# Expert weights: one 2 MB transfer per matrix instead of two halves

## The chip, the cores and the metric

The kernel runs on one core of a Trainium2 chip. The metric is the device time of one execution in microseconds. Three runs of the kernel before gave 1461.25, 1454.38 and 1459.13 us; the median is 1459.13 us.

## The reference

One encoder layer over 512 tokens of width 1024, all in float32: four token mixers, a cross-attention over 256 memory tokens, and then a mixture of experts. Only the last part is touched:

```
e_prob over 32 experts in 4 groups; each token goes to its 2 best experts of one group
hid = silu(xb @ w1[e]) * (xb @ w3[e])      # xb: the rows of expert e, w1 and w3: 1024 x 512
y   = hid @ w2[e]                          # w2: 512 x 1024
out = sum over a token's experts of weight * y ; x += out ; x = RMSNorm(x)
```

Each of w1[e], w3[e] and w2[e] is 2 MB (2,097,152 bytes), so an expert is 6 MB and all 32 are 201 MB. Every expert is loaded whatever the routing.

## The kernel before, in words

The mixers and the cross-attention come first and end at about 852 us of the span; the routing block follows, until about 896 us. Then comes the block of the experts, and last a short block that gathers the results, adds and normalizes.

**The expert block.** Experts are handled in order, 64 rows each. Five engines run their own programs, tied by semaphores:

- SyncE (SP) issues the weight loads. A matrix lies in DRAM so that each of the 128 partitions has one contiguous run of 16 KB of it. A piece is half of that run: 8 KB per partition, 1 MB in all. An expert is six pieces, loaded in the order W1A, W3A, W1B, W3B, W2A, W2B (line 1458). There are 18 slots of 1 MB, three experts deep. The twelve pieces of experts 0 and 1 are issued in the routing block already (line 1496), the six of expert 2 at the start of the expert block (line 1755). After that `ring` (line 1760) issues piece n of expert e as soon as piece n of expert e-3 has been used; SP takes them strictly in order, so a piece whose slot is free waits behind one whose slot is not.
- TensorE (PE) runs, for each expert q: `up(q)`, the transposes of the rows of q+1 (`turn_rows`), the transposes of the hidden values of q-1 (`turn_hidden`), `down(q-1)`. `up` is two halves: each half waits for its pieces of w1 and w3, multiplies (16 matmuls in the trace, line 1736), and its last matmul of each piece releases the piece's slot. `down` does the same with the two halves of w2 (line 1746). The slot semaphore is `s_used`.
- ScalarE copies results out of PSUM and takes the tanh; VectorE forms the hidden product; GpSimd (POOL) fetches the rows of an expert with an indirect DMA from `xn_scratch` two experts ahead (line 1793) and stores the results with another into `ys_scratch` (line 1800).

**The extra pass in the middle.** An expert with more than 64 rows needs a second pass. The passes stand between expert 15 and expert 16; the number is known only at run time, and in these inputs it is one. The steps: after `down(15)` the results are stored, POOL reads the job, loads a list of row numbers (`ibl`, line 1824), VectorE makes indices, POOL gathers the rows (`xo`, line 1829), and PE runs up and down on them in the slots of expert 13, which SP has refilled (line 1778). When this pass is over, PE raises `o_xo`. SP has issued the loads of experts 16 and 17 before, but waits for `o_xo` (line 1782) before it issues expert 18 and the others, since expert 18 takes the slots of the extra pass.

Of the kernel before, what the change touches and what calls it, by code (L numbers as in the profile page):

```python
# [92 lines left out]
def trunk(nc, a, out):  # L93
    stack = ExitStack()
    with stack:
# [1352 lines left out]
        PIECES, PW = 6, KD * FF // 2  # L1448
# [9 lines left out]
        W1A, W3A, W1B, W3B, W2A, W2B = range(PIECES)  # L1458

        def load_piece(sp, j, n, e):  # L1460
            src, h = (w13v[n % 2], n // 2) if n < 4 else (w2v, n - 4)
            sp.dma_start(raw[j][:], src[bass.ds(e, 1), :, h * PW:(h + 1) * PW].rearrange("o p f -> p (o f)")
                         ).then_inc(s_raw[j], 16)
# [209 lines left out]
        with ExitStack() as c:  # L1673
# [68 lines left out]
            def down_half(half, o, b, j):  # L1742
                for kk in range(2):
                    k = half * 2 + kk
                    for h, lo in ((0, 0), (1, FIRST)):
                        m = nc.tensor.matmul(ps_y[o][lo:lo + FIRST, :], hT[b][:, k * FIRST:(k + 1) * FIRST],  # L1746
                                             raw[j][:, kk * D + h * FF:kk * D + (h + 1) * FF],
# [6 lines left out]
            def _(sp):  # L1754
# [15 lines left out]
                with sp.If(n > 0):  # L1770
                    for n_ in range(PIECES):
                        consumed(sp, MID - DEEP, n_)
                    with sp.Fori(0, n) as r:
                        e = sp.value_load(jobs_dram[0:1, bass.ds(r * 4 + 1, 1)], min_val=0, max_val=EXPERTS - 1)
                        sp.wait_ge(o_xo, r + 1)
                        for n_ in range(PIECES):
                            src, h = (w13v[n_ % 2], n_ // 2) if n_ < 4 else (w2v, n_ - 4)
                            sp.dma_start(raw[OVER + n_][:], src[bass.ds(e, 1), :, h * PW:(h + 1) * PW].rearrange(
                                "o p f -> p (o f)")).then_inc(o_raw[n_], 16)
# [69 lines left out]
            def _(pe):  # L1849
# [43 lines left out]
                with pe.If(n > 0):  # L1893
                    pe.wait_ge(s_yo, MID)
                    with pe.Fori(0, n) as r:
# [13 lines left out]
                        for half, n_ in enumerate((W2A, W2B)):  # L1909
                            pe.wait_ge(o_raw[n_], r * 16 + 16)  # L1910
                            m = down_half(half, 0, 0, OVER + n_)
# [7 lines left out]
            def _(act):  # L1919
                def rows_in(q):  # L1920
                    act.wait_ge(s_tx, q + 1)
                    consumed(act, q - 2, W3B)
                    nc.scalar.copy(xT[q % 2][:], ps_x[:]).then_inc(s_xT, 1)  # L1923

                def hidden_in(q):
                    act.wait_ge(s_ht, q + 1)
                    consumed(act, q - 2, W2B)
                    nc.scalar.copy(hT[q % 2][:], ps_h[:]).then_inc(s_hT, 1)  # L1928

                def halves(q):  # L1930
                    consumed(act, q, W1B)
                    wait(act, s_hd, q)
                    nc.scalar.activation(tn[:], ps_u[q % 2][0:FIRST, :], ACT.Tanh, scale=0.5).then_inc(s_tn, 1)  # L1933
                    consumed(act, q, W3B)
                    nc.scalar.copy(h3[:], ps_u[q % 2][FIRST:P, :]).then_inc(s_h3, 1)

                def y_copy(q):
                    consumed(act, q, W2B)
# [246 lines left out]
```

## Time and profile before

| | |
|---|---|
| median of three runs | 1459.13 us |
| the profiled execution, own time | 1456.94 us |
| its span, first to last instruction | 1455.3 us |
| TensorE, mean granted clock | 0.958 of 2.4 GHz |
| PE busy | 1252.1 us, 86% of the span |
| weight loads `w_raw<-in_w` | 198 of 1024 KB, median 27.3 us from issue to landing |
| DMA packets | 50471, 301.55 MB |

198 loads are 33 times six pieces: 32 experts and the extra pass. In the rows further down, times in a timeline are from the span's start; "L1736" is a line of the kernel; text in brackets is how long the engine was idle before the row, and what ended it. A merged timeline row (x16) gives its first start and its busy time. A clock of 1.00 is 2.4 GHz, 0.50 is 1.2 GHz. "DMA share" is the mean busy share of the 16 DMA engines and can pass 1 a little. "To landing" is from the issue of a transfer to the semaphore that tells that it is in.

### The profile page before, as it was taken

Reading aid. Unit: us, or ns where it says so; the run is one execution under the profiler, and the core shown is the slowest. Engines: PE = TensorE matmul, PEld = TensorE weight load, DVE = VectorE, ACT = ScalarE, POOL = GpSimd, SP = SyncE. Lnnn points to the kernel's source line nnn. Section 1 sums busy time; section 2 is a strip of 40 time slices with the busy share of each in tenths; the row PEclk is TensorE's granted clock in tenths of the full one; section 3 lists DMA queues with packets and bytes.
Section 4 is the critical chain, followed back from the end, with each engine's and each line's share of the span. In section 5 each row is a group of like instructions: output and inputs, shape, how many; then the busy total and the mean of one; then the engine's idle time right before and its main releaser. Section 6 shows DMA issues by size and latency. Waiting matters only on the chain. (4 is left out here: it accounts for less than half of the span.)

```text
span 1455.3 us, 15532 instructions
## 1 busy us (share of the span) xinstructions
PE 1252.1 (86%) x6254; PEld 836.4 (57%) x6254; DVE 537.6 (37%) x996; ACT 388.1 (27%) x640; POOL 92.3 (6%) x118
## 2 busy tenths in 40 slices
PE   6999999999999998999998863998777489887780
PEld 5887887788678776888886642333333133333330
DVE  4334443566867459345365534110010001100004
ACT  5232222323542442243243221121111012111112
POOL 1000000000000000000000003111111101111100
PEclk9999999999999999999999986999999789999995
DMA  7222113112112222422331059999999989999975
GB/s 276 94 85 80 62 50 109 52 58 88 44 66 87 88 71 79 166 89 95 116 116 59 29 198 357 337 403 405 417 417 410 419 328 401 405 416 407 412 308 190
DMA packets 50471, 301.55 MB, mean 207 GB/s; under 512 B 8882, under 2 KB 9282, under 8 KB 20320
## 3 DMA queue, kind: packets, MB, share of 16 engines
q1 hardware_dynamic: 41792, 281.06, 50.0%
q0 software_dynamic: 8080, 17.41, 3.6%
q10 hardware_dynamic: 528, 2.10, 0.4%
q8 instruction: 50, 0.82, 0.2%
q14 instruction: 21, 0.17, 0.0%
HBM read 296.50 MB, written 12.93 MB: 213 GB/s over the span
## 5 line engine op out<-in xcount | busy, mean ns | idle before, releaser
L1736 PE MATMUL e_u<-w_raw,xT 128*64 128x512 f32 x1056 | 247.0, 614 | 57.9 <-DMA w_raw<-in_w 54.5
L1736 PEld LDWEIGHTS e_u<-w_raw,xT 128*64 128x64 f32 x1056 | 82.1, 141 | 217.5 <-issue 213.2
L1996 DVE SCALAR_TENSOR_TENSOR tn<-tn,e_u 64x512 f32<-64x512 f32 x32 | 21.7, 679 | 429.4 <-ACT tn L1933 429.4
L286 DVE TENSOR_TENSOR s_lo<-s_raw,s_hi 128x2048 fp32r<-128x2048 f32 (+1 forms) x68 | 138.4, 2035 | 33.5 <-ACT s_hi L281 32.9
L281 ACT CAST s_hi<-s_raw 128x2048 fp32r<-128x2048 f32 (+1 forms) x68 | 115.8, 1703 | 120.2 <-PE pz L495 43.3
L1746 PE MATMUL e_y<-w_raw,hidT 128*64 128x512 f32 x528 | 122.3, 606 | 15.4 <-ACT hidT L1928 15.0
L511 PE MATMUL pz<-hT_hi,s_hi 128*128 128x512 f32 x256 | 103.7, 405 | 10.0 <-DVE s_lo L286 10.0
L495 PE MATMUL pz<-hT_hi,s_hi 128*128 128x512 f32 x256 | 104.4, 408 | 0.0
L511 PE MATMUL pz<-hT_hi,s_lo 128*128 128x512 f32 x256 | 100.9, 394 | 0.0
L511 PE MATMUL pz<-hT_lo,s_hi 128*128 128x512 f32 x256 | 100.9, 394 | 0.0
L1923 ACT COPY xT<-e_x 128x512 f32<-128x512 f32 x32 | 18.7, 585 | 306.4 <-PE e_x L1721 306.4
L495 PE MATMUL pz<-hT_lo,s_hi 128*128 128x512 f32 x256 | 100.0, 391 | 0.0
L495 PE MATMUL pz<-hT_hi,s_lo 128*128 128x512 f32 x256 | 99.9, 390 | 0.0
L1746 PEld LDWEIGHTS e_y<-w_raw,hidT 128*64 128x64 f32 x528 | 35.4, 138 | 77.6 <-issue 57.6
L488 PE MATMUL pz<-s_hi,hT_hi 128*128 128x256 f32 x256 | 74.4, 291 | 0.0
L488 PE MATMUL pz<-s_lo,hT_hi 128*128 128x256 f32 x256 | 72.4, 283 | 0.0
L488 PE MATMUL pz<-s_hi,hT_lo 128*128 128x256 f32 x256 | 72.3, 283 | 0.0
L527 PE MATMUL pz<-zR,s_hi 128*128 128x512 f32 x192 | 63.0, 389 | 0.0
L511 PEld LDWEIGHTS pz<-hT_hi,s_hi 128*128 128x128 f32 x256 | 48.7, 190 | 22.5 <-DVE s_lo L286 11.7
L1800 POOL DMA_INDIRECT ys_scratch<-yo,idy x32 | 32.0, 1001 | 387.5 <-ACT yo L1940 387.5
L495 PEld LDWEIGHTS pz<-hT_hi,s_hi 128*128 128x128 f32 x256 | 48.3, 189 | 12.7 <-issue 3.9
L511 PEld LDWEIGHTS pz<-hT_hi,s_lo 128*128 128x128 f32 x256 | 49.0, 191 | 10.9 <-issue 1.0
(355 smaller groups left out, 1924.3 us busy)
## 6 DMA issues: line engine op xcount, KB each, us to landing
w_raw<-in_w SPq DMA_DIRECT2D x198, 1024.0 KB, 27.3
s_raw<-in_w_mix SPq DMA_DIRECT2D x30, 1024.0 KB, 4.8
s_raw<-in_w_gb SPq DMA_DIRECT2D x32, 768.0 KB, 4.3
s_raw<-in_w_out_pieces SPq DMA_DIRECT2D x4, 1024.0 KB, 4.8
yk<-ys_scratch SPq DMA_DIRECT2D x8, 512.0 KB, 8.7
x_sb<-in_x SPq DMA_DIRECT2D x4, 512.0 KB, 4.8
rel_bias<-in_rel_tiles POOLq DMA_DIRECT2D x8, 256.0 KB, 3.1
decay<-in_decay POOLq DMA_DIRECT2D x8, 256.0 KB, 4.6
```

The source lines that it names most:

```text
L281: nc.scalar.copy(w_hi[n % 2][:, 0:w], w_raw[n % 2][:, 0:w]).then_inc(w_himade, 1)
L286: nc.vector.tensor_tensor(w_lo[n % 2][:, 0:w], w_raw[n % 2][:, 0:w], w_hi[n % 2][:, 0:w].bitcast(F32), ALU.subtract).then_inc(w_split, 1)
L488: last = nc.tensor.matmul(pz[j][:, half * CW:(half + 1) * CW], hp[:, k, at:at + P], wp, start=(k == 0 and m == 0), stop=(k == KD - 1 and m ...
L495: last = nc.tensor.matmul(pz[j][:], wp, hp, start=(k == 0 and m == 0), stop=(k == KD - 1 and m == 2))
L511: last = nc.tensor.matmul(pz[0][:], wp, hp, start=(k == 0 and m == 0), stop=(k == KD - 1 and m == 2))
L527: last = nc.tensor.matmul(pz[1][:], wp, yp[:, k, :], start=(k == 0 and m == 0), stop=(k == KB - 1 and m == 2))
L1736: m = nc.tensor.matmul(ps_u[o][lo:lo + FIRST, :], xT[b][:, k * FIRST:(k + 1) * FIRST], raw[j][:, kk * FF:(kk + 1) * FF], start=k == 0, sto ...
L1746: m = nc.tensor.matmul(ps_y[o][lo:lo + FIRST, :], hT[b][:, k * FIRST:(k + 1) * FIRST], raw[j][:, kk * D + h * FF:kk * D + (h + 1) * FF], s ...
L1800: pool.indirect_dma_start(ys_halves, bass.IndirectOffsetOnAxis(idy[:, q:q + 1], 0), yo[b][:], None, bounds_check=last_y, oob_is_err=False) ...
L1923: nc.scalar.copy(xT[q % 2][:], ps_x[:]).then_inc(s_xT, 1)
L1996: nc.vector.scalar_tensor_tensor(tn[:], tn[:], 1.0, ps_u[b][0:FIRST, :], ALU.add, ALU.mult).then_inc(s_hm, 1)
```

## The change

The number of pieces falls from six to three and their size doubles. A transfer is now a whole matrix, 16 KB contiguous per partition. The ring has nine slots of 2 MB instead of 18 of 1 MB; memory and depth (three experts) stay; the order of the loads is W1, W3, W2. `up` waits for all of W1 and all of W3, then runs its 32 matmuls; both slots are released at its end. `down` waits for all of W2 and releases it at its end. ScalarE's waits name W1, W3, W2 in place of the second halves. The extra pass is changed in the same way. Arithmetic and its order over k stay the same.

```diff
-        PIECES, PW = 6, KD * FF // 2
+        PIECES, PW = 3, KD * FF
...
-        W1A, W3A, W1B, W3B, W2A, W2B = range(PIECES)
+        W1, W3, W2 = range(PIECES)
...
         def load_piece(sp, j, n, e):
-            src, h = (w13v[n % 2], n // 2) if n < 4 else (w2v, n - 4)
-            sp.dma_start(raw[j][:], src[bass.ds(e, 1), :, h * PW:(h + 1) * PW].rearrange("o p f -> p (o f)")
-                         ).then_inc(s_raw[j], 16)
+            src = w2v if n == W2 else w13v[n]
+            sp.dma_start(raw[j][:], src[bass.ds(e, 1), :, :].rearrange("o p f -> p (o f)")).then_inc(s_raw[j], 16)
...
-            def up_half(half, o, b, j1, j3):
+            def up_products(o, b, j1, j3):
                 done = []
-                for kk in range(4):
-                    k = half * 4 + kk
+                for k in range(KD):
                     for j, lo in ((j1, 0), (j3, FIRST)):
                         m = nc.tensor.matmul(ps_u[o][lo:lo + FIRST, :], xT[b][:, k * FIRST:(k + 1) * FIRST],
-                                             raw[j][:, kk * FF:(kk + 1) * FF], start=k == 0, stop=k == KD - 1)
-                        if kk == 3:
+                                             raw[j][:, k * FF:(k + 1) * FF], start=k == 0, stop=k == KD - 1)
+                        if k == KD - 1:
                             done.append(m)
...
                 def up(q):
                     pe.wait_ge(s_xT, q + 1)
                     wait(pe, s_hd, q - 1)
-                    for half, (n1, n3) in enumerate(((W1A, W3A), (W1B, W3B))):
-                        landed(pe, q, n1)
-                        landed(pe, q, n3)
-                        m1, m3 = up_half(half, q % 2, q % 2, slot(q, n1), slot(q, n3))
-                        m1.then_inc(s_used[slot(q, n1)], 1)
-                        m3.then_inc(s_used[slot(q, n3)], 1)
+                    landed(pe, q, W1)
+                    landed(pe, q, W3)
+                    m1, m3 = up_products(q % 2, q % 2, slot(q, W1), slot(q, W3))
+                    m1.then_inc(s_used[slot(q, W1)], 1)
+                    m3.then_inc(s_used[slot(q, W3)], 1)
...
                 def down(q):
                     pe.wait_ge(s_hT, q + 1)
                     wait(pe, s_yo, q - 1)
-                    for half, n in enumerate((W2A, W2B)):
-                        landed(pe, q, n)
-                        down_half(half, q % 2, q % 2, slot(q, n)).then_inc(s_used[slot(q, n)], 1)
+                    landed(pe, q, W2)
+                    down_products(q % 2, q % 2, slot(q, W2)).then_inc(s_used[slot(q, W2)], 1)
...
-                        for half, (n1, n3) in enumerate(((W1A, W3A), (W1B, W3B))):
-                            for n_ in (n1, n3):
-                                pe.wait_ge(o_raw[n_], r * 16 + 16)
-                            m1, m3 = up_half(half, 0, 0, OVER + n1, OVER + n3)
+                        pe.wait_ge(o_raw[W1], r * 16 + 16)
+                        pe.wait_ge(o_raw[W3], r * 16 + 16)
+                        m1, m3 = up_products(0, 0, OVER + W1, OVER + W3)
...
                 def halves(q):
-                    consumed(act, q, W1B)
+                    consumed(act, q, W1)
                     wait(act, s_hd, q)
...
-                    consumed(act, q, W3B)
+                    consumed(act, q, W3)
```

## Rows read from the trace of the kernel before

**Rows 1.** The page, second part: the span in 40 equal slices.
```profile
DMA  7222113112112222422331059999999989999975
GB/s 276 94 85 80 62 50 109 52 58 88 44 66 87 88 71 79 166 89 95 116 116 59 29 198 357 337 403 405 417 417 410 419 328 401 405 416 407 412 308 190
```

**Rows 2.** Waits, 860 to 1456 us: engine, line, releaser, total, times, longest.
```profile
PE e_u L1736 <- DMA w_raw<-in_w: 54.5, 38, 2.0
```

**Rows 3.** Timeline of PE in the steady stretch, a little more than one expert.
```profile
1048.93 3.65 PE L1736 MATMUL e_u<-w_raw,xT 128*64 128x512 f32 x16 [1.71 <-DMA w_raw<-in_w]
1052.51 1.09 PE L1721 MATMUL e_x<-ident,xs 64*128 64x64 f32 x8
...
1054.56 3.65 PE L1746 MATMUL e_y<-w_raw,hidT 128*64 128x512 f32 x16 [0.47 <-ACT hidT L1928]
1059.59 3.65 PE L1736 MATMUL e_u<-w_raw,xT 128*64 128x512 f32 x16 [1.38 <-DMA w_raw<-in_w]
1064.87 3.65 PE L1736 MATMUL e_u<-w_raw,xT 128*64 128x512 f32 x16 [1.62 <-DMA w_raw<-in_w]
```

**Rows 4.** Timeline of PE: an `up` whose weights are all there already.
```profile
1205.88 7.04 PE L1736 MATMUL e_u<-w_raw,xT 128*64 128x512 f32 x32
```

**Rows 5.** Timelines of PE and SP, the end of the expert block.
```profile
1391.39 3.65 PE L1736 MATMUL e_u<-w_raw,xT 128*64 128x512 f32 x16 [1.47 <-DMA w_raw<-in_w]
...
1406.22 3.65 PE L1736 MATMUL e_u<-w_raw,xT 128*64 128x512 f32 x16 [1.31 <-DMA w_raw<-in_w]
1409.80 0.69 PE L1727 MATMUL e_h<-ident,hd 64*128 64x64 f32 x4
...
1429.35 0.81 SPq L2040 DMA_DIRECT2D yk<-ys_scratch  x2
```

**Rows 6.** Timelines of PE and SP around the extra pass.
```profile
1112.19 3.65 PE L1736 MATMUL e_u<-w_raw,xT 128*64 128x512 f32 x16 [1.54 <-DMA w_raw<-in_w]
...
1123.49 5.35 PE L1736 MATMUL e_u<-w_raw,xT 128*64 128x512 f32 x16 [2.02 <-DMA w_raw<-in_w]
1129.11 3.65 PE L1736 MATMUL e_u<-w_raw,xT 128*64 128x512 f32 x16 [0.26 <-DMA w_raw<-in_w]
...
1161.13 1.11 PE L1721 MATMUL e_x<-ident,xo 64*128 64x64 f32 x8 [18.89 <-DMA xo<-xn_scratch,ibx]
...
1180.81 3.12 SPq L1462 DMA_DIRECT2D w_raw<-in_w  x6
```

**Rows 7.** Stretches: busy us (x) PE, PEld, DVE, ACT, POOL; PEclk, DMA share, GB/s.
```profile
1124.00:1128.00 4.00, 4.00 (x14) 1.51 (x12) 0.00 (x0) 0.00 (x0) 0.63 (x1) 0.59 0.99 405
1176.00:1180.00 4.00, 4.00 (x12) 0.98 (x8) 0.00 (x0) 0.00 (x0) 0.00 (x0) 0.58 0.18 76
1396.00:1400.00 4.00, 3.53 (x19) 1.47 (x20) 1.36 (x2) 1.92 (x4) 0.00 (x0) 1.00 1.01 426
1436.00:1438.00 2.00, 0.00 (x0) 0.00 (x0) 0.15 (x1) 1.98 (x3) 0.00 (x0) 0.50 1.02 404
1438.00:1440.00 2.00, 0.00 (x0) 0.00 (x0) 1.79 (x2) 0.31 (x2) 0.00 (x0) 0.50 1.02 418
1440.00:1442.00 2.00, 0.00 (x0) 0.00 (x0) 1.97 (x3) 1.15 (x2) 0.00 (x0) 0.50 1.03 422
```

**Rows 8.** DMA issues, by stretch: `ibl`, `xo`, the last store.
```profile
ibl<-list_scratch POOLq DMA_DIRECT2D x2, 0.2 KB, 5.0
xo<-xn_scratch,ibx POOLq DMA_INDIRECT x1, 6.3
ys_scratch<-yo,idy POOLq DMA_INDIRECT x1, 2.3
```

**Rows 9.** Timeline of SP and landing time: the first loads of expert 3.
```profile
913.85 0.34 SPq L1462 DMA_DIRECT2D w_raw<-in_w  x1
...
930.00 2.04 SPq L1462 DMA_DIRECT2D w_raw<-in_w  x2
...
w_raw<-in_w SPq DMA_DIRECT2D x1, 1024.0 KB, 13.8
```

More of the change, by code:

```diff
@@ L1729, in hidden_turned, with down_products @@
                 return last
-            def up_half(half, o, b, j1, j3):
+            def up_products(o, b, j1, j3):
                 done = []
-                for kk in range(4):
-                    k = half * 4 + kk
+                for k in range(KD):
                     for j, lo in ((j1, 0), (j3, FIRST)):
                         m = nc.tensor.matmul(ps_u[o][lo:lo + FIRST, :], xT[b][:, k * FIRST:(k + 1) * FIRST],
-                                             raw[j][:, kk * FF:(kk + 1) * FF], start=k == 0, stop=k == KD - 1)
-                        if kk == 3:
+                                             raw[j][:, k * FF:(k + 1) * FF], start=k == 0, stop=k == KD - 1)
+                        if k == KD - 1:
                             done.append(m)
                 return done
-            def down_half(half, o, b, j):
-                for kk in range(2):
-                    k = half * 2 + kk
+            def down_products(o, b, j):
+                for k in range(KF):
                     for h, lo in ((0, 0), (1, FIRST)):
                         m = nc.tensor.matmul(ps_y[o][lo:lo + FIRST, :], hT[b][:, k * FIRST:(k + 1) * FIRST],
-                                             raw[j][:, kk * D + h * FF:kk * D + (h + 1) * FF],
+                                             raw[j][:, k * D + h * FF:k * D + (h + 1) * FF],
                                              start=k == 0, stop=k == KF - 1)
@@ L1776, in _ @@
                         for n_ in range(PIECES):
-                            src, h = (w13v[n_ % 2], n_ // 2) if n_ < 4 else (w2v, n_ - 4)
-                            sp.dma_start(raw[OVER + n_][:], src[bass.ds(e, 1), :, h * PW:(h + 1) * PW].rearrange(
-                                "o p f -> p (o f)")).then_inc(o_raw[n_], 16)
+                            src = w2v if n_ == W2 else w13v[n_]
+                            sp.dma_start(raw[OVER + n_][:], src[bass.ds(e, 1), :, :].rearrange("o p f -> p (o f)")).then_inc(o_raw[n_], 16)
                     sp.nop()
@@ L1908, in _ @@
                         pe.wait_ge(o_hT, r + 1)
-                        for half, n_ in enumerate((W2A, W2B)):
-                            pe.wait_ge(o_raw[n_], r * 16 + 16)
-                            m = down_half(half, 0, 0, OVER + n_)
+                        pe.wait_ge(o_raw[W2], r * 16 + 16)
+                        m = down_products(0, 0, OVER + W2)
                         m.then_inc(o_dn, 1)
@@ L1921, in rows_in @@
                     act.wait_ge(s_tx, q + 1)
-                    consumed(act, q - 2, W3B)
+                    consumed(act, q - 2, W3)
                     nc.scalar.copy(xT[q % 2][:], ps_x[:]).then_inc(s_xT, 1)
@@ L1926, in hidden_in @@
                     act.wait_ge(s_ht, q + 1)
-                    consumed(act, q - 2, W2B)
+                    consumed(act, q - 2, W2)
                     nc.scalar.copy(hT[q % 2][:], ps_h[:]).then_inc(s_hT, 1)
                 def halves(q):
-                    consumed(act, q, W1B)
+                    consumed(act, q, W1)
                     wait(act, s_hd, q)
                     nc.scalar.activation(tn[:], ps_u[q % 2][0:FIRST, :], ACT.Tanh, scale=0.5).then_inc(s_tn, 1)
-                    consumed(act, q, W3B)
+                    consumed(act, q, W3)
                     nc.scalar.copy(h3[:], ps_u[q % 2][FIRST:P, :]).then_inc(s_h3, 1)
                 def y_copy(q):
-                    consumed(act, q, W2B)
+                    consumed(act, q, W2)
                     wait(act, s_ys[q % 2], 16 * (q // 2))
```

## The prediction

> **What bounds the kernel now.** I read the 40 slices first. From slice 25 on the DMA engines are at 9 tenths, with one dent in slice 33 and a fall in the last two, and the rate stands near 410 GB/s [rows 1]. Next the waits: PE waits for weights 38 times, 54.5 us in all [rows 2]. The timeline shows where: in each expert both halves of `up` wait for a landing, 1.71 and 1.38 us in the one shown, and `down` waits only 0.47 us for a copy [rows 3]. One expert takes 1064.87 - 1048.93 = 15.9 us. So the block of experts is paced by the DMA engines, and PE has some 3 us to spare in each. Two places are not paced by them. At the end, after the last wait for weights at 1406.22 us, PE's own chain runs down to the block's end, and the next block starts at 1429.35 [rows 5]. In the middle, the extra pass hangs on a serial chain that starts at `up(15)` (last wait 1129.11) and ends when SP may issue again, at 1180.81 [rows 6]; the DMA engines are nearly out of work before that (share 0.18, 76 GB/s at 1176 to 1180) [rows 7]. So three things set the end: the DMA rate up to 1129, the chain from 1129 to 1181, the DMA rate again up to 1406; then the tail.
>
> **Step A, the tail: +3.4 us.** The bytes are in the same order (4 MB of w1 and w3, then w2), so the last of w3 of expert 31 lands when its half W3B landed before, about 1406.2 [rows 5]. Before, half of `up` had been done by then and 3.65 us of matmuls were left. After, all of it starts there: 7.04 us [rows 4]. 7.04 - 3.65 = 3.39 us. Everything behind it (`turn_hidden(30)`, `down(30)`, `turn_hidden(31)`, `down(31)`, copy, store, block end) is one chain with no spare wait that could swallow it: PE goes on at 1409.80 without idle time [rows 5]. The merge of W2A and W2B adds nothing here, since w2 of expert 31 has landed before `down(31)`: it is 5 us of transfer behind w3, and `down(31)` comes over 9 us behind it.
>
> **Step B, the extra pass: +3.4 us.** Expert 15 is the same case: `up(15)` had half its work done when its second half's wait ended at 1129.11 [rows 6], so the chain to 1180.81 starts 3.39 us late. The DMA engines can't cover it, as they already run dry before SP's issue. The pass itself (weights landed long before its rows at 1161.13 [rows 6]) gains and loses nothing.
>
> **Step C, TensorE's clock: +2.5 us.** The first half of `up(15)` took 5.35 us in place of 3.65, after 2.02 us of waiting [rows 6], with a granted clock of 0.59 over 1124 to 1128 [rows 7]: part of it ran at 1.2 GHz. Waits of up to 1.71 us didn't do that [rows 3]. The change turns the two waits of an expert into one. In the steady stretch: `up` from 1048.93, 7.0 us; transposes and copy 1054.56 - 1052.51 = 2.05; `down` 3.65; PE is done at 1061.6 and waits until 1064.87, 3.2 us [rows 3, 4]. So I expect the drop often, at +1.7 us (5.35 - 3.65) for an `up`. Inside the steady stretch it is free: 12.7 + 1.7 = 14.4 us is still under 15.9, and the wait behind it is short again. It costs where PE's chain counts. Expert 15: `up(14)` from 1112.19, so `down(13)` ends about 1124.9 and the wait is 4.2 us [rows 6]: I take 1.7. Expert 31: from 1391.39 likewise 1404.1, a wait of 2.1 us [rows 5]: I take half, 0.8. Ends: 0 and 3.4.
>
> A rule speaks against the change here. The Trainium skill ("TensorE: Matmul & The Clock Gate", section "HAM oscillation — how this bites in real kernels") says that a kernel whose matmul bursts are separated by long waits for DMA falls back to the slow clock in every round. The row agrees with it for one wait of 2.02 us.
>
> **Step D, small transfers behind longer rows: +2.0 us.** The chain of the extra pass holds two small POOL transfers that run beside the full weight queue: `ibl` 5.0 us and `xo` 6.3 us, where the last result store, with no weights beside it, takes 2.3 [rows 8]. If the excess, 2.7 + 4.0 = 6.7 us, is time spent behind weight rows, it grows with the row's length, at most to double: +6.7. If it is anything else: 0. Nothing makes them shorter. The two rows differ by 1.3 us although one moves bytes and the other kilobytes, which looks more like a fixed delay than like taking turns; I take 2.0.
>
> **Step E, the start of the ring: +0.5 us.** Expert 3 now waits for the whole of `up(0)`: issue at 913.85 + 3.4 = 917.2. The queue covers that. W1A of expert 3 was issued at 913.85 and landed 13.8 us later, at 927.6 [rows 9]; one piece takes 1.0486 MB / 426 GB/s = 2.46 us [rows 7], so its bytes started about 925.2 and the engines were busy with older work until then. The four pieces of W1 and W3 last until 935.0. W2 is then issued whole when `down(0)` has used all of it, about 1.7 us after the half at 930.00 [rows 9], with 2.3 us to land something small: 934.0, a cover of 1 us. A late first gather (step D's excess again) would open a hole, at most 5 us; I take 0.5. In the steady stretch the cover is large: when w3 of q lands, 12.6 MB are still queued (w2 of q, all of q+1, w1 and w3 of q+2), and the next issue is 12.7 us later, when 7.6 MB are left, 18 us of work.
>
> **Step F, the transfers themselves: -2.7 us.** A row of 16 KB is not in the trace. Weights in 8 KB rows run at 426 GB/s with no small transfer beside them; the reload of the results in 4 KB rows runs at 418 and 422 [rows 7]. By 16 engines: 8192 x 16 / 426 = 307.7 ns a row, 4096 x 16 / 420 = 156.0 ns; twice the second less the first is a fixed 4.3 ns per row. An expert has 6 x 8 = 48 rows per engine and will have 24: 24 x 4.3 = 0.10 us saved. The DMA-paced parts hold 12.7 experts (w1 of 3 to w3 of 15) and 13.7 (18 to 31): 26.3 x 0.10 = 2.7 us. Ends from the neighbouring rows: with 404 GB/s for 4 KB the fixed part is 16.7 ns and the gain 10.5; with 405 for 8 KB (beside a gather) and 422 for 4 KB it is -13 ns, a loss of 8.2 [rows 7].
>
> The Trainium skill ("DMA: Bandwidth & Descriptors", section "Why small descriptors are slow (HBM only)") gives about 3 cycles per packet beside one per 32 bytes. That would be 256 + 3 against half of 512 + 3, an estimate of 0.6% or 2.3 us by that page. The rows above agree.
>
> SP's halved issues and PE's fewer waits stand beside transfers that take longer, and cost and save nothing.
>
> **Sum.** 3.4 + 3.4 + 2.5 + 2.0 + 0.5 - 2.7 = +9.1 us on the profiled execution's own 1456.94 us: 1466.0. That execution lies 2.2 us under the median of 1459.13; on the median the forecast is 1468 us. With every term at its low end 6.8 - 10.5 = -3.7 (1455); at its high end 6.8 + 3.4 + 6.7 + 5 + 8.2 = +30 (1489).
>
> **Rivals.**
> 1. *Only the bare exposure.* Clock and small transfers take no notice (C, D and E zero): 6.8 - 2.7 = +4.1, 1463 us. For it: most waits of PE so far left the clock alone, and `ibl` with a few bytes has nearly the delay of `xo`. Against it: the drop at 1123.49 after only 2.02 us.
> 2. *Faster: the fixed price of a row is larger.* One mechanism in the DMA engines, over 26.3 x 24 = 631 rows per engine saved. With C, D and E as forecast it decides the sign at (9.1 + 2.7) / 631 = 18.7 ns a row, and takes 0.5% off at 30 ns; then 1452 us. For it: the slowest reload slice gives 16.7. Against it: the two slices beside that one give 3 to 6.
> 3. *The slow clock in every round becomes the bound.* With a single wait per expert PE stays at 1.2 GHz through `up` and `down`: 12.7 us becomes about twice as much, 25 against 15.9, +9 for each of 26 experts: about 1700 us. This is the rule cited under step C taken to its end. Against it: the drop at 1123.49 was over by the next half, which took 3.65 again [rows 6], and an `up` that is 1.7 us longer shortens the very wait that caused it.
>
> **How the numbers follow.** Forecast 0.50, rival 1 0.38, rival 2 0.08, rival 3 0.04. A change under 0.5% (7.3 us) can't be told from none here. Slower than that: most of the forecast (0.42), rival 3 (0.04) and a little of rival 1 (0.04): 0.50. Faster by more: 0.06, the larger part of rival 2. The rest, 0.44, is within. The range 1457 to 1480 leaves out rival 3, nearly all of rival 2 below and the high ends of D, E and F taken together above.
>
> **What would show it.** In the profile after: 99 weight loads of 2048 KB; one wait of about 3 us per expert ahead of 32 matmuls, and some of these at 8.7 us in place of 7.0 (C); the last wait for weights followed by a full `up`, and some 26.5 us from it to the next block's first load in place of 1429.35 - 1406.22 = 23.1 (A); the same distance in the middle, 51.7 us before, at 55 or more (B, C, D), with `ibl` and `xo` at about 6 and 7.3 (D); clean slices at 428 to 429 GB/s (F). I am wrong if the distance between landings changes by more than 2%, if the middle's chain doesn't shift, or if SP's queue runs empty in the steady stretch.

## The result and the profile after

The changed kernel took 1477.2 us (median of 4 runs, 1473.15 to 1481.28) where the kernel before took 1459.48 (4 runs, 1454.38 to 1461.25). The ratio is 1.0127, with a 95% interval of 1.0089 to 1.0165 (so in brackets from here on): slower by some 18 us. A second set on another occasion, in which the kernel before had 1460.17, gave 1478.62, ratio 1.0113 (1.0090 to 1.0136). The forecast of 1468 had the direction and its range held the time, but it had only half of the loss. The profiled execution of the changed kernel took 1473.15 us, with a span of 1471.5.

The slices of the changed kernel, from the page (each is 36.8 us here; before: [rows 1]):

```profile
DMA  7222112202122212323322069999999969999964
GB/s 277 89 94 72 65 58 93 79 30 86 44 81 82 96 65 86 143 98 111 114 93 80 1 272 336 347 407 406 414 419 393 428 244 396 407 416 413 407 268 188
```

The shape is the old one: nine tenths of DMA work from slice 25 on. The dent in the middle, slice 33, went from 328 to 244 GB/s. Away from the middle and the end (slices 26 to 30 and 34 to 38) no slice differs by more than 10 GB/s. Here are the steady stretch and the middle of the two kernels, as stretches (columns as in [rows 7]; the last three are TensorE's granted clock, DMA share and GB/s). The changed kernel:

```profile
1000.00:1100.00 100.00, 81.35 (x376) 32.54 (x372) 9.40 (x14) 16.08 (x32) 12.13 (x13) 0.95 1.01 415
1136.00:1256.00 120.00, 88.07 (x412) 33.97 (x410) 9.97 (x17) 17.39 (x34) 12.90 (x14) 0.87 0.90 357
1184.00:1188.00 4.00, 1.47 (x8) 0.55 (x4) 1.36 (x2) 1.45 (x3) 0.00 (x0) 1.00 0.00 0
1188.00:1192.00 4.00, 3.65 (x16) 1.06 (x16) 0.00 (x0) 0.25 (x2) 0.00 (x0) 1.00 0.00 0
1260.00:1380.00 120.00, 98.66 (x444) 39.44 (x442) 9.54 (x14) 17.56 (x35) 13.68 (x15) 0.91 1.01 411
```

The kernel before, the same stretches:

```profile
1000.00:1100.00 100.00, 78.49 (x377) 31.52 (x378) 8.18 (x12) 15.05 (x30) 11.68 (x12) 1.00 1.01 413
1136.00:1256.00 120.00, 91.90 (x434) 35.89 (x432) 9.97 (x17) 18.46 (x36) 14.85 (x16) 0.89 0.96 382
1260.00:1380.00 120.00, 95.42 (x456) 38.25 (x452) 9.53 (x14) 17.56 (x35) 13.62 (x14) 0.99 1.01 412
```

Rows of 16 KB move 415 and 411 GB/s where rows of 8 KB moved 413 and 412; in a second profile of each kernel, further down, it is 417 and 409 against 414 and 414. But in the 120 us around the extra pass the mean fell from 382 to 357, and for 8 us of them the DMA engines moved nothing. As an estimate, (382 - 357) / 414 x 120 = 7.2 us of transfers are lost.

PE's timeline in the steady stretch shows what the change did to each expert (before: [rows 3]):

```profile
1052.62 7.09 PE L1734 MATMUL e_u<-w_raw,xT 128*64 128x512 f32 x32 [1.66 <-DMA w_raw<-in_w]
1059.64 1.09 PE L1720 MATMUL e_x<-ident,xs 64*128 64x64 f32 x8
...
1061.68 3.65 PE L1743 MATMUL e_y<-w_raw,hidT 128*64 128x512 f32 x16 [0.47 <-ACT hidT L1920]
1068.68 7.09 PE L1734 MATMUL e_u<-w_raw,xT 128*64 128x512 f32 x32 [3.35 <-DMA w_raw<-in_w]
```

There is one wait ahead of 32 matmuls, in place of two ahead of 16 each. From the landing at 988.74 us to that at 1116.33 eight experts take 15.95 us each; before, seven from 1001.02 to 1112.19 took 15.88. All waits of PE for weights together (engine, line, releaser, total, times, longest; before: [rows 2]):

```profile
PE e_u L1734 <- DMA w_raw<-in_w: 51.3, 20, 4.3
```

54.5 us in 38 waits became 51.3 in 20. PE waits as long, but in one piece. Now the middle, PE's timeline (before: [rows 6]):

```profile
1116.33 7.09 PE L1734 MATMUL e_u<-w_raw,xT 128*64 128x512 f32 x32 [3.36 <-DMA w_raw<-in_w]
...
1132.92 9.98 PE L1734 MATMUL e_u<-w_raw,xT 128*64 128x512 f32 x32 [3.88 <-DMA w_raw<-in_w]
1142.83 0.69 PE L1726 MATMUL e_h<-ident,hd 64*128 64x64 f32 x4
...
1173.98 1.11 PE L1720 MATMUL e_x<-ident,xo 64*128 64x64 f32 x8 [21.60 <-DMA xo<-xn_scratch,ibx]
1175.77 9.04 PE L1734 MATMUL e_u<-w_raw,xT 128*64 128x512 f32 x32 [0.68 <-ACT xT L1953]
...
1192.96 1.07 PE L1720 MATMUL e_x<-ident,xs 64*128 64x64 f32 x8 [1.16 <-ACT yoo L1960]
```

From the last weight wait of expert 15 to the transposes of `xo` it is 41.06 us, before 32.02. `up(15)` is whole behind that wait and partly at the lower of the two clocks, 1.2 GHz: 9.98 us in place of 3.65. Its first 3 us, as a stretch (TensorE's granted clock stands third from the end):

```profile
1133.00:1136.00 3.00, 3.00 (x8) 1.00 (x10) 0.00 (x0) 0.00 (x0) 0.00 (x0) 0.50 1.07 348
```

And the end (before: [rows 5]), PE and then SP:

```profile
1403.88 8.78 PE L1734 MATMUL e_u<-w_raw,xT 128*64 128x512 f32 x32 [3.09 <-DMA w_raw<-in_w]
...
1418.75 7.09 PE L1734 MATMUL e_u<-w_raw,xT 128*64 128x512 f32 x32 [0.46 <-DMA w_raw<-in_w]
1425.77 0.69 PE L1726 MATMUL e_h<-ident,hd 64*128 64x64 f32 x4
```
```profile
1445.34 0.80 SPq L2032 DMA_DIRECT2D yk<-ys_scratch  x2
```

1445.34 - 1418.75 = 26.59 us, before 23.13. Last, the small transfers, issue to landing in the last column (before: [rows 8], where `ibl` took 5.0 and `xo` 6.3):

```profile
xs<-xn_scratch,idx POOLq DMA_INDIRECT x32, 10.6
ibl<-list_scratch POOLq DMA_DIRECT2D x2, 0.2 KB, 5.8
xo<-xn_scratch,ibx POOLq DMA_INDIRECT x1, 7.7
```

Set side by side, the stages of two profiles of each kernel (each length is the difference of two starts in the timelines of SP and PE; the loads of expert 2 are the first of the expert block):

```
us                                                 before  before again  changed  changed again
start of the routing block                         853.88     856.65      857.07     857.72
to SP's loads of expert 2                           42.51      42.34       43.14      43.16
to the last weight wait of expert 15               232.72     234.63      232.71     232.21
  up(15) from there                                  3.58       3.58        9.91       7.01
  end of up(15) to the transposes of xo             28.44      28.60       31.15      37.66
to the transposes of expert 16                      20.09      19.15       18.98      22.09
to the last weight wait of expert 31               225.00     225.22      225.79     225.79
to the next block's first load                      23.13      23.14       26.59      28.28
to the end of the span                              25.95      25.49       26.16      26.08
```

From the routing block on, the means are 601.8 and 618.4 us: 16.6 us more, against 17.7 and 18.5 measured. Of these, 10.8 lie between the last weight wait of expert 15 and the transposes of `xo`, 0.9 in the extra pass, 4.3 in the tail. What lies ahead of the routing block is not the change's: a profile of the changed code without its extra pass reached that point at 853.70, and three profiles of kernels whose code up to there is that of before reached it at 857.68 to 857.84.

### The profile page after: what moved, and what is told of

Same layout as the page of the kernel before. It is cut to its first block and busy times, and to the rows that moved or that the text cites. A ratio compares the mean times of both kernels' runs of the same rounds, so it can differ in the third digit from the quotient of the medians.

```text
span 1471.5 us, 15394 instructions
## 1 busy us (share of the span) xinstructions
PE 1264.7 (86%) x6254; PEld 842.8 (57%) x6254; DVE 537.9 (37%) x996; ACT 388.1 (26%) x640; POOL 92.2 (6%) x118
## 5 line engine op out<-in xcount | busy, mean ns | idle before, releaser
L1734 PE MATMUL e_u<-w_raw,xT 128*64 128x512 f32 x1056 | 257.7, 644 | 54.7 <-DMA w_raw<-in_w 51.3
L1734 PEld LDWEIGHTS e_u<-w_raw,xT 128*64 128x64 f32 x1056 | 87.3, 148 | 220.2 <-issue 216.0
L1915 ACT COPY xT<-e_x 128x512 f32<-128x512 f32 x32 | 18.7, 585 | 314.5 <-PE e_x L1720 314.5
```

## The experiments

The theory: the DMA engines move whole matrices as fast as halves, and the change costs only in the two places where PE's chain and not the DMA sets the end, the middle and the tail. There are three causes there: the longer `up` behind the last landing, the low clock after a long wait, and small transfers that are slower beside rows of 16 KB. The rivals: each expert costs a little; or the rows alone; or the waits alone.

**Waits of the change, pieces of before.** All four pieces of w1 and w3 are waited for ahead of `up`, both of w2 ahead of `down`; loads, rows of 8 KB and the early release stay.

```diff
+                    for n in (W1A, W3A, W1B, W3B):
+                        landed(pe, q, n)
                     for half, (n1, n3) in enumerate(((W1A, W3A), (W1B, W3B))):
-                        landed(pe, q, n1)
-                        landed(pe, q, n3)
...
```

> The kernel before with one thing changed: `up` waits for all four 1 MB pieces of w1 and w3 before its first matmul, and `down` for both pieces of w2. Transfers stay at 1 MB in rows of 8 KB, slots are released as early as before. My theory (the loss is PE's last wait at experts 15 and 31, with the slow clock on top): the tail from the last landing to the next block's first load grows from 23.1 to about 26.5 us, the middle from the last landing of expert 15 to the extra pass's end by 3.4 to 6.3 us, `ibl` and `xo` stay at 5.0 and 6.3 us; in all +7 to +10 us (ratio 1.005 to 1.007), short of the changed kernel by the 2.7 us of slower small transfers. Rival (the size of the transfers themselves, or the late release of slots, costs the time): no change against before, ratio 0.998 to 1.002.

Measured: 1473.8 us, ratio 1.0086 (1.0063 to 1.0110), 13.6 us over the kernel before and 4.8 under the changed kernel beside it. Its `up(15)` waited 3.87 us and took 9.76; its tail was 26.58 (the next block's first load is at 1446.95):

```profile
1134.65 9.76 PE L1736 MATMUL e_u<-w_raw,xT 128*64 128x512 f32 x32 [3.87 <-DMA w_raw<-in_w]
...
1420.37 7.09 PE L1736 MATMUL e_u<-w_raw,xT 128*64 128x512 f32 x32 [0.72 <-DMA w_raw<-in_w]
```

Its small transfers were nearly those of before (`ibl` 5.3, `xo` 6.2). So the waits, with nothing of the longer rows, are most of the loss. It is also more than the 7 to 10 us expected: `up(15)` is 6.2 us longer than before, and from its end to the transposes of `xo` it is 31.1 us in place of 28.5, most of which is an idle stretch of POOL ahead of `ibl` (5.75 us, before 3.54) that is told further down. The 4.8 us that the changed kernel loses beyond this belong to longer rows, transfers of 2 MB and the later release of the slots together; no run takes these three apart.

**Halves for experts 15 and 31 alone.** In the changed kernel w1 and w3 of these two are loaded and used by halves.

```diff
+        SPLIT = (EXPERTS // 2 - 1, EXPERTS - 1)
...
+                    ks = range(KD)
+                    if q in SPLIT:
+                        pe.wait_ge(s_first[q, W1], 16)
+                        pe.wait_ge(s_first[q, W3], 16)
+                        up_products(q % 2, q % 2, slot(q, W1), slot(q, W3), range(KD // 2))
+                        ks = range(KD // 2, KD)
...
```

> The changed kernel, but experts 15 and 31 alone load w1 and w3 in two 1 MB halves each (rows of 8 KB) with a semaphore per half, and `up` of these two starts on the first halves. All other experts as in the changed kernel. My theory: the tail goes back from 26.6 to 23.1 us and the middle gives back 3.4 to 6.3 us, so 7 to 10 us under the changed kernel; what stays over the kernel before is the slower small transfers of the extra pass (about 2.7 us) and whatever comes ahead of the experts. Rival (row length or release costs time in every expert): within 2 us of the changed kernel.

Measured: 1468.71 us, ratio 1.0063 (1.0039 to 1.0088), some 10 us under the changed kernel. In the middle `up(15)` came back (halves of 3.60 and 3.65), but from its end to the transposes of `xo` it was still 33.7 us. The tail didn't come back: `up(30)`, still whole, began at 1398.24 after its wait, took 8.78 at the low clock, and `up(31)` came only at 1412.48, behind PE's own work, with all its weights there:

```profile
1398.24 8.78 PE L1736 MATMUL e_u<-w_raw,xT 128*64 128x512 f32 x32 [2.94 <-DMA w_raw<-in_w]
...
1412.48 7.04 PE L1736 MATMUL e_u<-w_raw,xT 128*64 128x512 f32 x32
```

What I had left out is that a whole `up(30)` pushes its lateness into expert 31: the exposure covers the last two experts.

**Rows of 4 KB.** The kernel before with each 1 MB piece loaded in rows of 4 KB; waits, sizes and order stay.

```diff
-            sp.dma_start(raw[j][:], src[bass.ds(e, 1), :, h * PW:(h + 1) * PW].rearrange("o p f -> p (o f)")
...
+            v = src.rearrange("e p (c h f) -> e p c h f", c=2, h=2)
+            return v[bass.ds(e, 1), :, :, h, :].rearrange("o p c f -> (o p) c f")
...
```

A piece is then every second 4 KB of a partition's run, and the order of the matmuls over k follows it.

> The kernel before with the same 1 MB pieces and waits, but a piece takes every second 4 KB of a partition's 16 KB (k = 0,1,4,5 and 2,3,6,7 for w1 and w3; 0,2 and 1,3 for w2), so its rows in DRAM are 4 KB. Theory of the prediction (a fixed 4.3 ns per row): 48 rows more per expert and engine, +0.21 us per expert, +5.4 us in all, and the period of an expert 15.9 to 16.1 us. Theory after the changed kernel's trace, whose period did not move (no fixed price that counts): period within 0.05 us of 15.9, total within 2 us of before. On the small transfers: if they wait behind weight rows, gathers fall from 7.1 to 5 to 6 us, stores from 6.5 to about 5.5, `xo` from 6.3 to 5.5; if not, they stay.

Measured: 1477.53 us, ratio 1.0119 (1.0094 to 1.0144), and for other reasons than the changed kernel. Its steady stretch:

```profile
1000.00:1100.00 100.00, 80.36 (x385) 32.66 (x383) 8.93 (x14) 16.99 (x34) 11.68 (x12) 0.98 1.03 409
```

409 GB/s and not 413. By 16 engines that is 4096 x 16 / 409 = 160.2 ns a row, and 317.4 for 8 KB at 413: a fixed 2 x 160.2 - 317.4 = 3.0 ns, near the 4.3 of step F. Small transfers got faster (`ibl` 4.8, `xo` 5.7, and `xs` as below, first with 8 KB, then with 4 KB), and from the last weight wait of expert 15 to the transposes of `xo` it is 31.20 us, before 32.0:

```profile
xs<-xn_scratch,idx POOLq DMA_INDIRECT x32, 7.7
```
```profile
xs<-xn_scratch,idx POOLq DMA_INDIRECT x32, 6.5
```

From the transposes of expert 16 to the last weight wait of expert 31 it is 230.5 us where before it was 225.1, at 407 GB/s from 1260 to 1380 us in place of 412. The other loss is in the routing block, 49.2 us in place of 42.5. There SP issues the twelve pieces of experts 0 and 1, here with rows of 4 KB (SP, then PE) and then before with rows of 8 KB:

```profile
859.63 20.44 SPq L1466 DMA_DIRECT2D w_raw<-in_w  x12
...
880.76 8.63 PE L1555 MATMUL r_r<-h3T,w_rt 128*36 128x512 f32 x16 [5.86 <-PEq L141]
```
```profile
855.67 10.39 SPq L1462 DMA_DIRECT2D w_raw<-in_w  x12
```

A row of SP runs from its first start to its last end. SP is done at 880.07, and PE, which can't begin the router's products before every engine has left the first part of the block, starts them at 880.76 after 5.86 us without work (before: 0.94) and partly at the low clock (8.63 us, before 7.03). With rows of 16 KB the same bytes are six pieces, issued in 3.33 us.

**The changed kernel again**, on the same chip as the three above:

> The changed kernel once more, to see which parts of its profile repeat. My theory: the middle (+7.9 us) and the tail (+3.5 us) repeat within 2 us; the +3.2 us that its first profile showed ahead of the routing block, in code that the change does not touch, is chance and will be elsewhere between 0 and 4. Rival: the early part is slower in every profile of this kernel.

Measured: 1478.62 us, as told. Its profile is the fourth column of the stages. That execution took 1481.64 us, the longest of its set, as the 1473.15 of the first profile was the shortest of its own; so the means of the two say more than either. The place where it lost most is not that of the first profile. PE:

```profile
1133.09 7.09 PE L1734 MATMUL e_u<-w_raw,xT 128*64 128x512 f32 x32 [0.63 <-DMA w_raw<-in_w]
...
1177.76 1.11 PE L1720 MATMUL e_x<-ident,xo 64*128 64x64 f32 x8 [28.12 <-DMA xo<-xn_scratch,ibx]
...
1425.64 8.78 PE L1734 MATMUL e_u<-w_raw,xT 128*64 128x512 f32 x32 [2.26 <-DMA w_raw<-in_w]
```

`up(15)` runs at full clock, since `up(14)` (10.01 us) had been slowed and so shortened the wait. But `xo` comes 37.66 us after it, and from 1184 to 1200 us the DMA engines move nothing. In the tail it is the other way round: `up(31)` is slowed here (8.78 us), where it was not in the first profile. POOL's timeline names two parts of the 37.66, here and then in the first profile of before:

```profile
1150.56 1.00 POOL L1796 DMA_INDIRECT ys_scratch<-yo,idy  x1 [3.74 <-ACT yo L1932]
1160.69 1.15 POOL L1820 DMA_DIRECT2D ibl<-list_scratch  x2 [9.14 <-issue]
1170.15 0.98 POOL L1825 DMA_INDIRECT xo<-xn_scratch,ibx  x1 [8.31 <-DVE ibx L2005]
```
```profile
1147.68 1.15 POOL L1824 DMA_DIRECT2D ibl<-list_scratch  x2 [3.54 <-issue]
```

The wait for `ibl`'s landing and DVE's sums is 8.31 where before it was 5.86; and between POOL's store and the issue of `ibl`, where POOL reads the count and the number of the job from DRAM, 9.14 us pass. That gap was 3.54 and 3.61 in the two profiles of before.

**The kernel before again**, for a second profile:

> The kernel before, unchanged, for a second profile of it. The first profile reached the start of the routing block at 853.88 us, while the changed kernel and three experiments, whose code up to there is the same, reached it at 857.07 to 857.84. If the 3.2 us belong to that one execution, this profile reaches it at 857 to 858 and has a span of about 1458 to 1459, and the changed kernel's loss from there on stays 13 to 15 us. Rival: the code ahead of the routing block is truly 3 us slower in the other kernels (its place in memory, say): then 853 to 855 again. Otherwise as in the first profile: last weight wait of expert 15 to the extra pass's transposes 32.0 us, last weight wait of all to the next block's first load 23.1, ibl about 5.0, xo about 6.3.

Measured: 1460.43 us, the second column of the stages. The start of the routing block is at 856.65, so the 3 us ahead of it belonged to the first execution.

**A warm clock, first try.** Six matmuls of no use ahead of the wait for weights.

```diff
...
+                    if 7 <= q < MID or q >= 22:
+                        for _ in range(6):
+                            nc.tensor.matmul(ps_w[0:FIRST, :], ident[:, 0:FIRST], x_sb[:, 0, 0:FF],
+                                             start=True, stop=True)
```

> The changed kernel, with six matmuls of no use (identity by x, into a PSUM bank of their own, about 1.3 us) ahead of the wait for weights of experts 7 to 15 and 22 to 31. Theory (the clock is a term of its own, some 3 us in the middle and 0 to 2 in the tail): no up is slowed any more, up(14), up(15) and up(30) take 7.1 us in place of 8.4 to 10.0, the way from the last weight wait of expert 15 to the extra pass's transposes falls from 41 to 38, the tail is 26.6, and the time is 2 to 5 us under the changed kernel's: about 1473 to 1476, ratio to before 1.008 to 1.011 where the changed kernel had 1.0113 to 1.0127. The period of an expert stays 15.9 us. Rival (the slowed ups are hidden, the loss is exposure and small transfers alone): times as the changed kernel's, 1477 to 1479.

Measured: 1509.64 us, ratio 1.0343 (1.0326 to 1.0360). I had mis-sized the matmuls: six into the same 64 rows of the PSUM tile (`ps_w[0:FIRST]`) take some 5 us. The timeline shows PE as the bound, without a wait:

```profile
1037.87 4.88 PE L1857 MATMUL e_warm<-x_sb,ident 128*64 128x512 f32 x11
1042.17 0.64 PE L1735 MATMUL e_u<-w_raw,xT 128*64 128x512 f32 x1
...
1055.51 4.88 PE L1857 MATMUL e_warm<-x_sb,ident 128*64 128x512 f32 x11
```

1055.51 - 1037.87 = 17.64 us per expert. As a test of the clock it failed. It does show how small PE's spare time is, some 3 us of 15.9.

**A warm clock, second try.** Four such matmuls, into the two halves of the PSUM tile by turns (the edit is shown against the first try).

```diff
-                        for _ in range(6):
-                            nc.tensor.matmul(ps_w[0:FIRST, :], ident[:, 0:FIRST], x_sb[:, 0, 0:FF],
-                                             start=True, stop=True)
+                        for lo in (0, FIRST, 0, FIRST):
+                            nc.tensor.matmul(ps_w[lo:lo + FIRST, :], ident[:, 0:FIRST], x_sb[:, 0, 0:FF],
+                                             start=True, stop=True)
```

> The changed kernel with matmuls of no use ahead of the wait for weights, as in the kernel of six, but four, in both column groups by turns, for about 1.8 us in place of the 5.2 that made PE the bound there (17.6 us per expert). Theory (clock a term of its own): the period stays 15.9 us, waits for weights fall to 1 to 2 us, no up of experts 8 to 15 and 23 to 31 is slowed, and the time is 2 to 5 us under the changed kernel's, ratio to before 1.008 to 1.011. Rival (clock hidden): 1.0115 to 1.0125. A second thing that could show: the stretch from up(15)'s end to the extra pass's transposes, which was 28.4 and 28.6 us in the two profiles of before and 31.2 and 37.7 in the two of the changed kernel, is no matter of the clock and stays at 31 to 38.

Measured: 1474.31 us, ratio 1.0094 (1.0075 to 1.0113). PE ahead of the extra pass (four matmuls take 1.89 us here, where six took some 5):

```profile
1129.32 1.89 PE L1857 MATMUL e_warm<-x_sb,ident 128*64 128x512 f32 x8
1133.10 7.09 PE L1735 MATMUL e_u<-w_raw,xT 128*64 128x512 f32 x32 [1.89 <-DMA w_raw<-in_w]
1140.12 0.69 PE L1727 MATMUL e_h<-ident,hd 64*128 64x64 f32 x4
...
1175.03 1.11 PE L1721 MATMUL e_x<-ident,xo 64*128 64x64 f32 x8 [25.37 <-DMA xo<-xn_scratch,ibx]
```

No `up` behind these matmuls was slowed, where the changed kernel had 9 slowed after a wait for weights. Against the changed kernel's two sets the time is 0.2 and 0.3% lower, 3 to 5 us, as the theory had it, but the intervals overlap: that the drops are gone is shown, what it gives back in time is not. And the stretch from `up(15)` to `xo` stays long, 1175.03 - 1140.12 = 34.9 us, at full clock: it is not the clock's.

**Without the extra pass**, both kernels: the only stretch but the tail in which PE's chain sets the end is taken away.

```diff
...
-                do.after(nc.vector.tensor_copy(jobs[:, 2:3], rank[:, EXPERTS * BLOCKS - 1:EXPERTS * BLOCKS]))
+                do.after(nc.vector.memset(jobs[:, 2:3], 0.0))
```

These two kernels leave out the rows of an expert beyond its first 64; the part not shown fills `ys_scratch` with x, long before the routing block.

> The kernel before without its extra pass: the count of extra passes is set to 0, so rows of an expert beyond its first 64 are not computed (the results' scratch is filled with x earlier, in the long trunk). Takes away the serial chain in the middle. Expected about 25 us under the kernel before: 6.3 MB of weights less (15 us) and the hole ahead of expert 18 (about 9 us): 1430 to 1440 us. It stands beside the next kernel, of which it is the comparison.

> The changed kernel without its extra pass, in the same way. Theory (the loss sits in the two places where PE's chain and not the DMA sets the end: some 8 us around the extra pass, 3.5 to 5 in the tail, and about 1 in the start of the ring): against the kernel before without its extra pass only the tail and the start remain, 3 to 6 us, ratio 1.002 to 1.004, and in its trace the tail is 26.6 us against 23.1. Rival (every expert costs a little more, because transfers in rows of 16 KB or the waits are slower everywhere): the loss stays 13 to 18 us, ratio about 1.010.

Measured: 1440.29 and 1445.22 us, ratios 0.9871 (0.9853 to 0.9888) and 0.9907 (0.9889 to 0.9926) to the kernel before. The first is at the upper end of what was expected. They are 4.9 us apart, give or take 4, a ratio of 1.003 where with the extra pass it is 1.011 to 1.013. Some 13 of the 18 us are gone with the middle. The tails, the kernel before and then the changed one, PE's last wait (its rest of the tail is SP's first load of the next block, at 1411.75 and 1413.93):

```profile
1388.95 3.65 PE L1740 MATMUL e_u<-w_raw,xT 128*64 128x512 f32 x16 [1.50 <-DMA w_raw<-in_w]
```
```profile
1387.71 7.09 PE L1738 MATMUL e_u<-w_raw,xT 128*64 128x512 f32 x32 [2.23 <-DMA w_raw<-in_w]
```

22.80 and 26.22: 3.4 of the 4.9 us. From the routing block on the two profiles are 4.6 us apart, which leaves some 1 us for all 32 experts. This rules out the rival by which the loss sits in every expert.

**The extra pass's rows early.** If the middle costs because no queued weights cover its chain, cover will hide it. POOL stores the results of experts 14 and 15 behind the extra pass, so that `ibl` and `xo` no longer stand behind `down(15)`.

```diff
-                    if q:
+                    if 0 < q < MID - 1:
                         store(q - 1)
-                store(MID - 1)
...
                     pool.nop()
+                store(MID - 2)
+                store(MID - 1)
```

> The kernel before, where POOL stores the results of experts 14 and 15 after the extra pass's own transfers in place of ahead of them, so that ibl and xo no longer stand behind down(15) on POOL. Theory (the chain from up(15) to SP's restart is serial and leaves the DMA engines without work for some 8 to 10 us ahead of expert 18): the extra pass's transposes follow down(15) within a few us in place of 18.9 us of waiting, SP restarts some 15 us earlier, the hole in the DMA share around 1176 to 1184 us goes, and the time falls by 7 to 10 us: 1450 to 1453, ratio 0.993 to 0.995. Rival (the DMA engines had queued work enough, or the late stores of 14 and 15 hold up yo of experts 16 and 17 and with it PE): within 2 us of before.

> The same move of POOL's two stores in the changed kernel. Theory (in the middle, the later end of up(15), the slowed clock and the slower small transfers cost only because no queued weights cover them): with 15 us of cover they are hidden, and against the kernel before with the same move only the tail's 3.5 us and about 1 of the start remain, 3 to 7 us; against the kernel before it is 2 to 6 us faster, and 19 to 23 faster than the changed kernel. Rival (the loss sits in every expert): 13 to 18 us over the kernel before with the same move.

Measured: the kernel before with the move 1456.91 us, ratio 0.9963 (0.9950 to 0.9975); the changed kernel with it 1463.02, ratio 1.0009 (0.9998 to 1.0020). Their distance falls from 18 to 6.1 us, inside the 3 to 7 that the theory gave. The first gained 5 us and not 7 to 10; the second came out level with the kernel before, where 2 to 6 us under it were expected. The middle, before with the move and changed with the move:

```profile
1136.00:1256.00 120.00, 100.58 (x456) 38.68 (x454) 11.33 (x19) 19.89 (x39) 13.70 (x14) 0.93 1.01 408
```
```profile
1136.00:1256.00 120.00, 97.99 (x425) 36.51 (x423) 9.99 (x17) 17.99 (x35) 14.85 (x16) 0.87 0.96 385
```

408 in place of 382, and 385 in place of 357. In the changed kernel the middle is not hidden altogether (in an execution that took 1465.79 us, the longest of its set). Some of the hole comes back later, because POOL's moved stores now stand ahead of the gather for expert 18. PE waits for it in the changed kernel:

```profile
1205.01 1.14 PE L1720 MATMUL e_x<-ident,xs 64*128 64x64 f32 x8 [6.27 <-DMA xs<-xn_scratch,idx]
```

**Both remedies.** The changed kernel with the move and with halves for experts 14, 15, 30 and 31; the other 28 stay whole. The edit is shown against the halves for 15 and 31.

```diff
-        SPLIT = (EXPERTS // 2 - 1, EXPERTS - 1)
+        SPLIT = (EXPERTS // 2 - 2, EXPERTS // 2 - 1, EXPERTS - 2, EXPERTS - 1)
```

> The changed kernel with POOL's two stores moved, as in the kernel before this one that carries that move, and with w1 and w3 of experts 14, 15, 30 and 31 loaded and used by halves (all others whole, with one wait each). Theory (the change costs only where PE's chain sets the end: both ends' exposure, the slowed up there, and the small transfers of the middle): the tail goes back to 23 us, up(15) and up(31) start by halves at the normal clock, and the time comes to 1455 to 1460, level with the kernel before with the same move (1456.9) or up to 3 us over it for slower small transfers, and not above the kernel before. Rival (each of the other 28 experts costs a little more when loaded whole): it stays where the changed kernel with the move was, 1462 to 1465.

Measured: 1457.78 us, ratio 0.9993 (0.9980 to 1.0005): level with the kernel before. The end, PE:

```profile
1406.31 3.65 PE L1736 MATMUL e_u<-w_raw,xT 128*64 128x512 f32 x16 [1.49 <-DMA w_raw<-in_w]
```

The next block's first load is at 1429.45, so the tail is 23.14 us, that of before to 0.01. By the ratios it is 0.3% (4 us) over the kernel before with the same move, a little more than the 3 expected; its middle ran at 403 GB/s against 408, with a wait of 7.80 us for the gather of expert 18. The fastest of all kernels here is the kernel before with POOL's move, 0.37% under the kernel before.

## Why the prediction was right, and where it was short

*What bounds the kernel.* Right. Where DMA sets the pace, the change moved nothing: 15.88 and 15.95 us per expert. Nearly all of the loss sat in the two places named.

*Step A, the tail, 3.4.* Right: 26.59 - 23.13 = 3.46 in the profile, 3.42 without the extra pass, and 0.01 when halves are given back to the last two experts. One thing was missing: expert 30's whole `up` matters too, as the halves for 31 alone showed. With B it is 6.8 of the 9.1 us, so the direction was no luck.

*Step B, `up(15)`, 3.4.* Right: 7.01 where 3.58 stood, at full clock.

*Step C, the clock, 2.5.* The size was about right, its place was not fixed. The first profile lost 2.9 at `up(15)` and nothing at `up(31)`; the second nothing at `up(15)` and 1.7 at `up(31)`: 2.3 on the mean; with two executions, the closeness to 2.5 is partly luck. Which expert is hit changes with the execution. A slowed `up` shortens the wait of the next, which was then 1.95 us at most, but a long wait alone does not decide: of the 20 waits for weights in the profile 9 were followed by a slowed `up` (waits of 1.95 to 4.28 us), 11 not (0.40 to 3.45). The extra pass, held for equal, took 0.9 more on the mean, also by the clock: in the second profile its `down` took 6.38 us, where it took 5.35 and 3.65 before. The section of the Trainium skill that the prediction cited for the slow clock ("TensorE: Matmul & The Clock Gate", "HAM oscillation — how this bites in real kernels") fits these 9, but not as far as every round, and rival 3 with it failed: PE's slow rounds stayed inside the 15.9 us.

*Step D, small transfers behind longer rows, 2.0.* This is the term that was mis-sized: it took the slower transfers for all that could grow on the way from `up(15)` to `xo`. From the end of `up(15)` to `xo`'s transposes the two profiles of before took 28.44 and 28.60, those of the changed kernel 31.15 and 37.66: 2.6 and 9.1 more, 5.9 on the mean. Other kernels with rows of 16 KB had 33.7 (halves at 15 and 31), 34.9 and 34.9 (both warm ones); with 8 KB and the changed waits it was 31.1; with 4 KB 27.6. `ibl` and `xo` themselves grew by 0.8 and 1.4 us in the first profile and 1.6 and 1.2 in the second, 2.5 on the mean, about as forecast. What I had not counted is POOL's gap ahead of `ibl`, 2.9 us longer on the mean: 3.54 and 3.61 before, 3.69 with 4 KB rows, 5.75 with 8 KB rows and the changed waits, and 3.77, 5.42, 6.64, 7.01 and 9.14 with 16 KB. So it isn't the row length alone that makes it long. With POOL's stores moved out of its way, and a gather ahead of it in their place, it was 2.06, 2.07 and 2.51 beside weights in rows of 8 and of 16 KB, which points to the store without proving it. In the code nothing else stands there but two waits for transfers of the routing block, a branch and two reads of a number from DRAM, and in none of these gaps does the trace show a packet of the two instruction queues (q8 and q14). Whether the reads wait behind the weights or behind the store was not tried and stays open.

*Step E, the start of the ring, 0.5, and step F, the transfers, -2.7.* Together -2.2 was forecast. Measured, to the last weight wait of expert 15: +0.7 and -1.2 on the means; from expert 16 to that of 31: +0.7. Together +0.2. Step E's cover of 1 us did not hold: from 930 to 945 us the DMA share is 0.92 in both profiles of the changed kernel and 1.01 in both of before, a hole of some 1.3 us, within the range given; even so the way to the last weight wait of expert 15 did not grow. Step F failed as a size: the fixed price per row is there between 4 and 8 KB (3.0 ns), but from 8 to 16 KB the rate is 412 to 414 before and 409 to 417 after. The estimate of 0.6% worked out from the Trainium skill's "DMA: Bandwidth & Descriptors", section "Why small descriptors are slow (HBM only)", is not borne out over the whole of the block either.

*The sum.* 9.1 was forecast, 16.6 found between the profiles; the errors of D and of F both made the forecast too low. D is 3.9 of the difference, E and F 2.4, the extra pass 0.9, and 0.3 is spread over C and the end. *The rivals:* the bare exposure (1463) fails at C and D; a gain by long rows (1452) at the unchanged rate; the slow clock as the bound (1700) at the unchanged period.

## What to carry to other kernels

Where transfers pace a loop, as here, coarser pieces cost next to nothing inside it and nearly all they cost at its ends: count the places where a serial chain takes over from the DMA, and price the change there, with the expert ahead of the last as well. Such a place is worth more attention than the pieces: moving two stores out of the chain gave 5 us to the kernel before and took the changed kernel's loss from 18 to 6 relative to it. Small transfers that lie on a chain paid here for the length of the rows that another queue moved beside them, and what else an engine does on that chain can grow as well; take the chain's length from more than one execution.

## What the runs showed of the hardware

A small transfer's time follows the row length of the stream beside it, at a nearly equal rate (409, 413 and 415 GB/s). With weights in rows of 4, 8 and 16 KB, a gather of 64 rows (`xs`) landed after 6.5, 7.7 and 10.6 us, a store of results after 6.0, 6.7 and 8.3, and the 2 MB store of xn on ACT's queue after 14.8, 18.7 and 23.1. From 8 to 16 KB the size of a transfer doubles as well; from 4 to 8 KB it stays 1 MB. Shorter rows have a price on the issuing side: for the first 12.6 MB of weights SP was busy issuing for 20.44 us with rows of 4 KB, 10.39 with 8 KB and 3.33 with 16 KB. A landing came a median 19.1 us after its issue with 4 KB in place of 27.3 with 8 KB; at 409 and 413 GB/s these are 7.8 and 11.3 MB, an estimate of what stood queued, its own bytes with it.
